# Two tiles of a projection taken from the rows ahead of a norm's root, in a two-layer decoder step on one core

## The edit

- The first two tiles behind three of the four norms (`rms1` of both layers, `rms0` of the second) are made from the rows times the gain alone, without the root; VectorE multiplies the two results by the root as it takes them out of PSUM (`raw_up`, `raw_keys`, `raw_queries`), where ScalarE copied them before. Their high parts are made by ScalarE and low parts by VectorE while the last tiles ahead of the norm run. The sums of squares go into the middle of the first of these tiles, in two other banks of PSUM. The normalised blocks are made for the third tile.
- The low parts of all eight normalised blocks are made by VectorE; GpSimd made four of them before. This holds at the first norm too.
- GpSimd makes the low part of a weight tile in parts of two blocks (128 x 256) instead of one instruction.
- Some waits and loads are moved: the wait for `iqs`, the first logits of attention, the loads of pages and of `d_eg` in the delta rule, the numbers in the plan of the gates.

```diff
-    spots = [(('att', i), 2) for i in range(18)]
-    spots += [('snew', 16)] + [(('l2', t), 6) for t in range(8)] + [('spT', 6), ('s_new', 4)]
-    spots += [(('prep', c), 4) for c in range(4)] + [(('inv', i), 16) for i in range(5)]
+    spots = [(('att', i), 2 if i else 4) for i in range(18)]
+    spots += [('srep', 6), ('snew', 16)] + [(('l2', t), 6) for t in range(8)] + [('spT', 6), ('s_new', 4)]
+    spots += [(('prep', c), 4) for c in range(4)] + [(('inv', i), 15) for i in range(5)]
     for c in range(5):
         if c == 4:
             spots.append(('s_oT', 4))
-        spots.append((('start', c), 6 if c < 4 else 10))
+        spots.append((('start', c), 6 if c < 4 else 9))
         for s in levels_of(c):
             spots += [(('Y', c, s), 2 if c < 4 else 3), (('T', c, s), 2 if c < 4 else 3)]
...
         def early_back(c):
 
             sp.dma_start(g.d_dec[:, :], chunk_rows(g.scratch_q, c)).then_inc(early_in.sem, early_in.next(by=16))
+
+        def growth_back(c):
+
             if c:
...
-            value_pages(VALUES_FIRST + VALUES_EACH * (c - 1) + VPAGES, VALUES_FIRST + VALUES_EACH * c + VPAGES)
+            first = VALUES_FIRST + VALUES_EACH * (c - 1) + VPAGES
+            value_pages(first, first + 3)
+            if c > 1:
+                growth_back(c - 1)
+            value_pages(first + 3, first + VALUES_EACH)
             if c < 4:
...
-            po.tensor_tensor(split_view(lo, t), tile_of(t), split_view(hi, t).bitcast(F32), ALU.subtract).then_inc(
-                w_lo.sem, w_lo.next(t))
-
-        def input_rest(k):
-
-            po.wait_ge(act_out.sem, act_out.at(('uh', k)))
-            po.tensor_tensor(g.ulo[:, k, :], ux[:, k, :], g.uhi[:, k, :].bitcast(F32), ALU.subtract).then_inc(
-                pool_out.sem, pool_out.next(('u', k)))
...
+            low, high, whole = split_view(lo, t), split_view(hi, t), tile_of(t)
+            n_k = whole.shape[1]
+            for k in range(0, n_k, 2):
+                ks = slice(k, min(k + 2, n_k))
+                part = po.tensor_tensor(low[:, ks], whole[:, ks], high[:, ks].bitcast(F32), ALU.subtract)
+            part.then_inc(w_lo.sem, w_lo.next(t))
...
+        for t in TILES:
             weights(*t)
-            if t == ('up0_1', 0):
-                for k in range(1, KD, 2):
-                    hidden_rest(k)
 
...
+        def sums_by_halves(key, banks, ready, src):
+
+            for half in range(2):
+                pe.wait_ge(banks[half].drained, banks[half].claim(key))
+            ready()
+            for half in range(2):
+                pe.matmul(banks[half].ap[:, 0:HT], ones, src[:, half * HT:half * HT + HT],
+                          start=True, stop=True).then_inc(banks[half].filled, 1)
+
...
+            dense_tile('ik', 1, 'ik', 0, g.uhi, g.ulo, u_ready)
+            dense_tile('iq0', 0, 'iq', 0, g.uhi, g.ulo)
...
+            dense_tile('ik', 1, 'ik', 0, g.uhi, g.ulo, raw_ready, between=lambda k: sums_by_halves(
+                'rms0', X[2:4], squares_summed, g.xsum) if k == 5 else None)
+            dense_tile('iq0', 0, 'iq', 0, g.uhi, g.ulo, used='raw_used')
...
+        dense_tile('iq1', 1, 'iq', 1, g.uhi, g.ulo, u_ready if layer else None, small_turned)
...
-        pe.wait_ge(act_out.sem, act_out.at('iqs'))
...
+            elif (h, k) == (H - 1, 6):
+                logits(0)
...
-                for _ in range(3):
-                    value_page(next(pages))
+                value_page(next(pages))
...
+            for i in pages if c < 4 else ():
+                value_page(i)
...
-        column_sums('rms1', 0, [((lambda: pe.wait_ge(vec_out.sem, vec_out.at('hsquares'))), g.f_sum)])
+
+        def raw_h_ready(k):
+
+            pe.wait_ge(vec_out.sem, vec_out.at(('hraw', k)))
+
+        def hidden_sums(k):
+
+            if k == 5:
+                sums_by_halves('rms1', X[0:2], lambda: pe.wait_ge(vec_out.sem, vec_out.at('hsquares')), g.f_sum)
+        dense_tile(('up', 0, 0, 0), 0, 'up0_0', 0, g.hhi, g.hlo, raw_h_ready, hidden_sums)
+        dense_tile(('up', 0, 0, 1), 1, 'up0_0', 1, g.hhi, g.hlo)
 
 
         for f in range(2):
-            for j in range(FH):
+            for j in range(1 - f, FH):
                 for i in range(2):
                     dense_tile(('up', f, j, i), i, f'up{f}_{j}', i, g.uhi, g.ulo,
-                               h_ready if (f, j, i) == (0, 0, 0) else None)
+                               h_ready if (f, j, i) == (0, 1, 0) else None)
             if f and layer + 1 < DEPTH:
...
+        def raw_high(l, k):
+
+            act(g.uhi[:, k, :], g.x[:, k, :], scale=par('mix', k)).then_inc(act_out.sem, act_out.next(('rawh', l, k)))
...
+            if layer and k < KD - 1:
+                ac.wait_ge(pe_out.sem, pe_out.at(('raw_used', k)))
+            elif layer:
+                ac.wait_ge(PJ[0].filled, PJ[0].at('iq0'))
             act(g.uhi[:, k, :], ux[:, k, :]).then_inc(act_out.sem, act_out.next(('uh', k)))
...
+            act(g.hhi[:, k, :], g.x[:, k, :], scale=par('ffn', k)).then_inc(act_out.sem, act_out.next(('hrawh', k)))
             ac.wait_ge(act_out.sem, act_out.count)
-        rsqrt(g.f_act[:, :], PJ[0], 'rms1', 1.0 / D, 'rstd1')
+        rsqrt_halves(g.f_act[:, :], X[0:2], 'rms1', 1.0 / D, 'rstd1')
...
+        def raw_low(l, k):
+
+            ve.wait_ge(act_out.sem, act_out.at(('rawh', l, k)))
+            stt(g.ulo[:, k, :], g.x[:, k, :], par('mix', k), g.uhi[:, k, :].bitcast(F32), ALU.mult, ALU.subtract).then_inc(
+                    vec_out.sem, vec_out.next(('raw', l, k)))
+            ve.wait_ge(vec_out.sem, vec_out.count)
...
+        def raw_keys():
+
+            ve.wait_ge(PJ[1].filled, PJ[1].at('ik'))
+            for i in range(LAST - 4, LAST):
+                ve.wait_ge(st_ffn[i % 4].sem, st_ffn[i % 4].at(i, layer - 1))
+            x = PJ[1].ap
+            for dst, n in ((g.smallT[:, :], slice(64, 76)), (g.ik[0:64, :], slice(0, 64)), (g.ik[64:P, :], slice(0, 64))):
+                ins = tt(halves(dst), x[n, :, 0:HT], by_rstd0(n), ALU.mult)
+                ins.then_inc(vec_steps.sem, vec_steps.next())
+                ve.wait_ge(vec_steps.sem, vec_steps.count)
+            ve.engine_nop().then_inc(PJ[1].drained, 1)
+
+        def raw_queries():
+
+            ve.wait_ge(PJ[0].filled, PJ[0].at('iq0'))
+            tt(halves(g.iq[:, 0, :]), PJ[0].ap[:, :, 0:HT], by_rstd0(slice(0, P)), ALU.mult).then_inc(PJ[0].drained, 1)
+            ve.wait_ge(PJ[0].drained, PJ[0].at('iq0'))
...
-            tt(ux[:, k, :], ux[:, k, :], g.rstd0[:, :], ALU.mult).then_inc(vec_out.sem, vec_out.next(('uf', k)))
+            if layer:
+                ve.wait_ge(x_kept[k].sem, x_kept[k].at((layer, k), layer - 1))
+                ins = stt(ux[:, k, :], ux[:, k, :], par('mix', k), g.rstd0[:, :], ALU.mult, ALU.mult)
+            else:
+                ins = tt(ux[:, k, :], ux[:, k, :], g.rstd0[:, :], ALU.mult)
+            ins.then_inc(vec_out.sem, vec_out.next(('uf', k)))
             ve.wait_ge(vec_out.sem, vec_out.count)
-            if k % 2:
-                ve.wait_ge(act_out.sem, act_out.at(('uh', k - 1)))
-                tt(g.ulo[:, k - 1, :], ux[:, k - 1, :], g.uhi[:, k - 1, :].bitcast(F32), ALU.subtract).then_inc(
-                        vec_out.sem, vec_out.next(('u', k - 1)))
+            if layer and k == 1:
+                raw_keys()
+            for j in (k - 1, k) if k == KD - 1 else (k - 1,) if k else ():
+                ve.wait_ge(act_out.sem, act_out.at(('uh', j)))
+                tt(g.ulo[:, j, :], ux[:, j, :], g.uhi[:, j, :].bitcast(F32), ALU.subtract).then_inc(
+                        vec_out.sem, vec_out.next(('u', j)))
                 ve.wait_ge(vec_out.sem, vec_out.count)
-
...
-            ts(g.h_gain[:, k, :], g.x[:, k, :], par('ffn', k), None, ALU.mult).then_inc(vec_steps.sem, vec_steps.next())
-            ve.wait_ge(vec_steps.sem, vec_steps.count)
+            ve.wait_ge(act_out.sem, act_out.at(('hrawh', k)))
+            stt(g.hlo[:, k, :], g.x[:, k, :], par('ffn', k), g.hhi[:, k, :].bitcast(F32), ALU.mult, ALU.subtract).then_inc(
+                    vec_out.sem, vec_out.next(('hraw', k)))
+            ve.wait_ge(vec_out.sem, vec_out.count)
...
+        def raw_up(i):
+
+            ve.wait_ge(PJ[i].filled, PJ[i].at(('up', 0, 0, i)))
+            pad, x, r = g.f_pad[i], PJ[i].ap, g.f_act
+            own = lambda ap: ap.rearrange("p (b t) -> p b t", b=DB)
+            for dst, src, by in ((pad[:, 2:2 + HT], x[:, 0, 0:HT], r[:, 0:HT]),
+                                 (pad[:, 2 + HT:2 + SEQ], x[:, 1, 0:SEQ - HT], r[:, HT:SEQ])):
+                tt(dst, src, by, ALU.mult).then_inc(vec_steps.sem, vec_steps.next())
+                ve.wait_ge(vec_steps.sem, vec_steps.count)
+            tt(pad[:, 514:514 + DB * 6].rearrange("p (b w) -> p b w", b=DB)[:, :, 2:6], own(x[:, 1, SEQ - HT:HT]),
+               own(r[:, SEQ:NT]), ALU.mult).then_inc(PJ[i].drained, 1)
+            ve.wait_ge(PJ[i].drained, PJ[i].at(('up', 0, 0, i)))
```

(116 more changed lines are left out.)

52 lines of the change are left out of this document (22 added, 30 removed).

## The computation

```python
def _rms(x, g):
    y = x * lax.rsqrt(jnp.mean(x * x, axis=-1, keepdims=True) + EPS)
    return y * g

def _layer(x, ...):
    u = _rms(x, norm_mix)
    (dn_qkv, dn_z, dn_b, dn_a, r_q, r_k, r_v, r_g,
     a_q, a_k, a_v, i_q, i_k, i_w, gate) = split(u @ w_in)
    # three branches read these columns: gated DeltaNet, retention,
    # sparse attention (an indexer i_q, i_k, i_w picks the keys)
    h = x + (sum of sigmoid(gate_i) * branch_i @ w_branch_i) @ w_o
    a, ffn_conv_new = _causal_conv(_rms(h, norm_ffn) @ w_up, ffn_conv0, ffn_conv_w)
    a_gate, a_val = split(a)
    return h + (silu(a_gate) * a_val) @ w_down
```

## Where the time went without the edit

| | |
|---|---|
| time, median of 3 runs | 2759.83 us (2754.49 to 2760.95) |
| profiled execution | 2748.16 us, its span 2746.4 us |
| TensorE busy | 2599.7 us (95%) |
| VectorE, ScalarE, GpSimd busy | 1491.3, 1130.4, 825.2 us |
| granted TensorE clock, mean | 0.975 |
| longest chain, share of TensorE | 78% |

### One profiled run, no edit

One profiled execution on the slowest core, in us unless ns is written; L12 is line 12 of the kernel. 1 busy time (PEld: TensorE's weight loads), 2 busy tenths in 40 slices (PEclk: granted clock), 3 DMA queues, 4 the chain that ended last, 5 costly groups with the idle time before them and its releaser, 6 DMA issues.

```text
span 2746.4 us, 53043 instructions
## 1 busy us (share of the span) xinstructions
PE 2599.7 (95%) x21242; PEld 2416.2 (88%) x21242; DVE 1491.3 (54%) x2221; ACT 1130.4 (41%) x2221; POOL 825.2 (30%) x378
## 2 busy tenths in 40 slices
PE   6999989999999989999979999999999998999999
PEld 4888978898879989999968889788988898999998
DVE  4386667733336656246335857675423376561662
ACT  4531444452234355245445324445322353552553
POOL 2231311221113444444332223112211143444442
PEclk8999999999999989999989999999999999999999
DMA  6323325546636322332332233353665562223322
GB/s 199 93 79 109 98 89 163 156 153 200 203 109 221 116 71 83 95 93 79 106 89 79 68 104 110 93 171 117 196 198 160 156 228 62 78 74 104 93 69 70
DMA packets 386595, 331.98 MB, mean 121 GB/s; under 512 B 54462, under 2 KB 326560, under 8 KB 385838
## 3 DMA queue, kind: packets, MB, share of 16 engines
q10 hardware_dynamic: 261076, 186.25, 22.8%
q1 hardware_dynamic: 125274, 142.34, 16.9%
HBM read 283.46 MB, written 45.07 MB: 120 GB/s over the span
## 4 chain that ended last, share of the span: by engine, by line
PE 78%; DVE 10%; DMA 4%; ACT 3%; issue 2%; SPq 1%; ACTq 0%; POOL 0%; DVEq 0%
PE big L966 53%; PE aux L1036 3%; PE big L958 3%; PE big L960 3%; PE big L959 3%; DVE mx L2295 2%; PE aux L1323 2%; DMA d_pad<-in_cache_v 1%; DVE sel L2297 1%; PE big L1383 1%; DMA d_conv<-in_cache_v 1%; DVE s_pT L2297 1%; PE big L1300 1%; DMA d_pad<-in_state_dn 1%; DVE h_gain L2834 1%
## 5 line engine op out<-in xcount | busy, mean ns | idle before, releaser
L920 POOL TENSOR_TENSOR w_lo<-w_raw,w_hi 128x1024 fp32r<-128x1024 f32 (+3 forms) x358 | 803.5, 2245 | 1851.0 <-ACT w_hi L1618 1851.0
L966 PE MATMUL big<-uhi,w_hi 128*128 128x272 f32 x3168 | 698.0, 302 | 42.5 <-DVE ulo L2268 16.9
L966 PE MATMUL big<-uhi,w_lo 128*128 128x272 f32 x3168 | 664.6, 292 | 0.0
L966 PE MATMUL big<-ulo,w_hi 128*128 128x272 f32 x3168 | 663.1, 291 | 0.0
L966 PEld LDWEIGHTS big<-uhi,w_hi 128*128 128x128 f32 x3168 | 505.4, 192 | 102.6 <-issue 73.8
L966 PEld LDWEIGHTS big<-ulo,w_hi 128*128 128x128 f32 x3168 | 507.5, 192 | 0.0
L966 PEld LDWEIGHTS big<-uhi,w_lo 128*128 128x128 f32 x3168 | 504.6, 192 | 0.0
L1618 ACT ACTIVATE w_hi<-w_raw 128x1024 fp32r<-128x1024 f32 (+3 forms) x358 | 341.8, 955 | 264.7 <-PE big L966 205.5
L958 PE MATMUL big<-uhi,w_hi 128*128 128x272 f32 x768 | 245.9, 320 | 2.1 <-ACT gate_out L1618 2.1
L960 PE MATMUL big<-uhi,w_lo 128*128 128x272 f32 x768 | 224.8, 293 | 0.0
L959 PE MATMUL big<-ulo,w_hi 128*128 128x272 f32 x768 | 224.6, 293 | 0.0
(11 more groups left out here) (389 smaller groups left out, 3945.6 us busy)
## 6 DMA issues: line engine op xcount, KB each, us to landing
w_raw<-in_w_in ACTq DMA_DIRECT2D x68, 1024.0 KB, 5.5
w_raw<-in_w_up ACTq DMA_DIRECT2D x88, 512.0 KB, 5.0
kpage<-in_cache_k SPq DMA_DIRECT2D x128, 256.0 KB, 2.7
w_raw<-in_w_down ACTq DMA_DIRECT2D x32, 704.0 KB, 4.6
d_conv<-in_cache_v SPq DMA_DIRECT2D x64, 256.0 KB, 3.2
d_pad<-in_cache_v SPq DMA_DIRECT2D x64, 256.0 KB, 3.0
scratch_g<-gate_out ACTq DMA_DIRECT2D x48, 272.0 KB, 2.5
sig<-scratch_g SPq DMA_DIRECT2D x48, 272.0 KB, 3.5
```

Of the source, the lines that this page charges most:

```text
L920: po.tensor_tensor(split_view(lo, t), tile_of(t), split_view(hi, t).bitcast(F32), ALU.subtract).then_inc(w_lo.sem, w_lo.next(t))
L966: mm = pe.matmul(out[:, half, 0:HT], w, x[:, half * HT:half * HT + HT], start=first, stop=last)
```

## Expected

TensorE was taken to bound the kernel, idling at norms: 34 us gained there, 5 from iqs and 4 from value pages, less 2 at the first norm, sum 41 us; 2718 us predicted, range 2700 to 2738 us.

## On the chip

The kernel now needs 2.5% less time.

| | before | changed |
|---|---|---|
| time, median of 4 runs each | 2757.16 us (2750.24 to 2760.95) | 2687.54 us (2680.83 to 2689.50) |
| profiled execution's span | 2746.4 us | 2687.6 us |
| TensorE busy, same 21242 instructions | 2599.7 us | 2578.0 us |
| VectorE busy | 1491.3 us | 1408.0 us |
| GpSimd busy | 825.2 us | 1039.5 us |

The changed kernel is faster: 0.9746 of the time before, 95% interval 0.9718 to 0.9774, or 69.6 us by the medians. Of these, 21.7 us are TensorE's busy time, for the same instructions, and 37.1 us its idle time (146.7 to 109.6 us, span less busy time).

The account below looks back on a forecast made before the run.

Parts of the forecast that it names:

- the term for the parts: GpSimd's subtraction cut in parts: the prediction's sum of 41 us holds no gain for it.
- 34 forecast: At the three norms with raw tiles: 51 us lost, third tiles still 17 us late in all, a gain of 34 us.
- 2 us longer forecast: At the first norm: VectorE's four further low parts cost 2 us.
- 4 us of gain were forecast: Delta rule: the spread loads of value pages give back 4 of 7.0 us of waits.
- 51 us of loss at three norms: Path at both layers' rms1, 17.3 us lost each, and the second layer's rms0, 16.8 us; together about 51 us.
- the longest wait for the sum of squares: Second layer's rms0: 8.4 us of loss, added to half of the 16.9 us for low parts, 16.8 us.
- 5 to 6 were forecast: Third tile behind each norm: still ends late by 5 to 6 us, held by VectorE's multiplications and low parts.
- the forecast's way to a slower kernel: GpSimd's cut costs more per tile, VectorE waits oftener, third tiles start late; about 2775 us, slower with chance 0.03.
- The row that told it: One VectorE operation beside GpSimd took 2.16 us, 1.57 until GpSimd's ended; read as about 0.6 us free.
- TensorE's slow restart: Around the first rms1 the granted clock is 0.69, so part of the 17.3 us loss is a slow restart.
- 5 us, for both layers: The moved wait for iqs gives back 5 of its 6.5 us.

## Review

### Why the kernel is 70 us faster and not 41

The main cause of the measured 69.6 us is two things of nearly equal size. The raw tiles (the two tiles made without the root) behind three norms give about 33 us: without them the changed kernel took 2719.0 us, 36.8 us below before; in the traces 24 us of this stand at the norms themselves. GpSimd's subtraction in parts gives about 30 us: with it whole the changed kernel took 2715.7 us, 40.0 us below before, and the parts alone, put into the kernel before, took 26.3 us off (17 to 32). The moved waits give 18.0 us on top of these, and 8.5 us when alone.

The forecast was 41 us, with the direction right and the time 12 us below its range. The step that failed is the term for the parts: the sum put them at nothing, and they gave 26 to 30 us. All the rest of the change together, the kernel with whole instructions, gave 40.0 us where the sum had 41. That this agrees to 1 us is luck in part. In its trace the three norms are 31.3 us shorter (34 forecast) and the first norm 2.2 us shorter (2 us longer forecast), but the delta rule, for whose loads 4 us of gain were forecast, is 5.2 and 3.8 us longer in the two layers, and the projections with retention, which the forecast left out, are about 7 and 6 us shorter.

The three amounts on top of the rest (32.8, 29.6, 18.0) sum to 80 us and not to 70. Each is known to about 13 us, so this does not show that the parts of the change help one another: with the raw tiles out, the other three together gave 36.8 us, and the parts and the moves alone gave 26.3 and 8.5, together 34.8.

Point by point:

- The norms. The forecast took 51 us of loss at three norms, of which 17 would stay, a gain of 34; the traces show 33.8 us less in those stretches. For the second layer's `rms0` it counted the longest wait for the sum of squares, 8.4 us; that wait stands at the first norm, is 8.4 us in the changed kernel too, and the second layer's was 2.5 us. At the first layer's `rms1` the two raw tiles and the sums between them run from 949.5 to 962.4 us without a wait worth naming; the third tile then waits for VectorE block by block, in the changed kernel (start, length, engine, idle time before it):

```profile
964.59 1.14 DVE L2944 SCALAR_TENSOR_TENSOR h_gain<-x,par,f_act 128x544 f32<-128x544 f32 x1
...
965.76 1.13 DVE L2949 TENSOR_TENSOR ulo<-h_gain,uhi 128x544 fp32r<-128x544 f32 x1
...
966.95 0.52 PE L949 MATMUL big<-uhi,w_hi 128*128 128x272 f32 x2 [1.32 <-DVE ulo L2949]
...
969.28 0.52 PE L949 MATMUL big<-uhi,w_hi 128*128 128x272 f32 x2 [1.32 <-DVE ulo L2949]
```

  It ends 4.3 us late, and two waits for the banks behind it add 3.1 us, so 7.4 us stay at this norm where 5 to 6 were forecast. The size came out through another composition, though, and so by luck in part: without the raw tiles the three stretches were already 9.9 us shorter, by the rest of the change, and the raw tiles brought the other 23.9.
- VectorE's low parts. The forecast counted it as 2 us lost at the first norm that VectorE makes all eight low parts of the rows. That step was wrong in sign. Before, GpSimd made half of these low parts at 1.34 us each, and VectorE's multiplication next to it was held meanwhile: a pair of them took 2.66 us. With VectorE making all eight, a multiplication and a low part take about 1.5 us together, and the chain of eight blocks lasts 12.2 us where it lasted 14.2 (in the kernel without raw tiles). The first norm, up to the end of the tile `iq1`, took 66.5 us in the changed kernel instead of 70.6; with GpSimd's subtraction whole it took 68.4 us, so about 2 of these 4 us are the low parts'. The Trainium skill, "GPSIMD Engine Reference", section "Engine selection", has GpSimd about twice as slow as VectorE for an elementwise operation with two inputs; the trace agrees, 1.34 to 1.35 us against 0.72.
- GpSimd in parts. This is the step that failed: the sum gave the parts nothing, and the forecast's way to a slower kernel even took them for a cost. They do cost GpSimd (825 to 1040 us busy, at 39% of the span), but GpSimd is off the path. What counts is how long one instruction of it keeps VectorE waiting: the longest addition or product on 128 x 544 took 2.93 us before, 1.83 us with parts of four blocks, 1.32 us with parts of two, and the changed kernel took 2715.7, 2706.5 and 2687.5 us with whole tiles, parts of four and parts of two. The row that told it was known ahead, an addition of 2.16 us that ended 0.6 us behind GpSimd's; it was used as a cost of one place and not followed to the other places where the path runs through VectorE. The Trainium skill, page "SBUF", section "Who interferes with whom", has it that VectorE operations with two inputs in SBUF share a read port with GpSimd and that the holder keeps it for the whole instruction; the traces agree, since a product beginning 0.06 us into a GpSimd instruction of 2.41 us took 2.93 us, and VectorE's additions from PSUM took 0.72 us on the mean before and after. Where the gain of the parts lies is traced for about half of the 18 us between the traces of before and of the parts alone, at the `wo` tiles (4.6 us over both layers), the first norm and the two `rms1` (4.4 us); that the rest comes by the same way, and by the clock that follows a wait, is argued.
- The clock. The forecast took TensorE's slow restart into account at the three norms and nowhere else. Over the trace the same matmuls were busy for 21.7 us less, at a mean granted clock of 0.986 instead of 0.975. At the `wo` tiles a wait of 1.99 us was followed by a stretch at the lower level (1.2 instead of 2.4 GHz), and without the wait there was none: 51.85 became 49.41 us. It does not follow each time: with whole instructions put back, the second layer's `wo` tiles started behind the same wait of 1.99 us at a granted clock of 1.00. In one execution this part is uneven: in the changed kernel the projections with retention took 244.74 us in the first layer and 238.52 us in the second, for the same work at a granted clock of 0.97 and 1.00, so a stage's share of the gain is known to some 6 us only.
- The wait for `iqs`. The forecast counted 5 us, for both layers, for moving this wait of TensorE for ScalarE; it gave about 2.8. TensorE takes the next tile at once, and then waits at the sums of the decays (3.7 us for `gate`, where the wait for `iqs` was 6.5). The first layer's stretch from the end of `iq1` to the end of the third tile behind it (length, busy time and instructions of each engine, granted clock), before:

```profile
70.56:98.74 28.18, 24.94 (x174) 22.90 (x174) 9.17 (x13) 16.82 (x38) 7.12 (x3) 0.94 0.38 103
```

In the kernel before with the moves alone, at the same granted clock, it is 1.4 us shorter, and the second layer's is as long as this one:

```profile
70.44:97.21 26.77, 24.93 (x173) 22.93 (x174) 7.74 (x13) 16.83 (x38) 7.13 (x3) 0.94 0.40 109
```

  In the changed kernel TensorE's idle time in it is shorter too (1.9 instead of 3.2 us), but a lower granted clock took as much, and it is as long as before:

```profile
66.46:94.59 28.13, 26.27 (x174) 24.15 (x174) 7.07 (x13) 16.84 (x38) 8.66 (x12) 0.88 0.38 103
```

- The other moves. The forecast had 4 us for the value pages. TensorE's waits for them fell by 7.1 us (12.3 to 5.2), but its wait for ScalarE at the gates grew by 9.3 (2.1 to 11.4 us; 14.4 beside whole instructions). The delta rule with the branch products became 3.1 and 4.1 us shorter in the two layers of the changed kernel, and 6.5 and 5.8 us longer when the moves stood alone, without the parts. That the parts make this difference by shortening the wait at the gates was not tried by itself.

What stays open: where the rest of the parts' gain lies, what the moves give beside the rest (8.5 us alone and 18.0 on top, which the times do not tell apart), and the raw tiles by themselves, without the parts and the moves, which were not run.

### What to carry to other kernels

An engine that is off the path can still hold one that is on it: look for VectorE operations of one shape whose durations scatter (0.72 to 2.93 us here) and see which GpSimd instruction they end behind; cutting that instruction may cost GpSimd a quarter more and still pay. A norm's root can be applied to the result of the product behind it, which keeps TensorE at work and at its clock while the root is made; price the gap with the restart, and let the tile behind bear the chain that is left. When a wait is moved, ask what the next wait on the same engine is: here of 6.5 us of waits about 2.8 came back, and the rest was handed on.

### What the runs showed of the hardware

The cut costs little by itself: four parts of 128 x 256, undisturbed, took 2.81 us together, where one instruction of 128 x 1024 took 2.36 to 2.41 us. Beside VectorE the parts were themselves held, as the two engines took turns, so that a part took 857 ns on the mean over the whole changed kernel instead of 0.70 us; in order of time, the changed kernel behind the branch products:

```profile
895.22 11.72 POOL L931 TENSOR_TENSOR w_lo<-w_raw,w_hi 128x256 fp32r<-128x256 f32 x12 [1.52 <-ACT w_hi L1639]
...
897.95 0.90 DVE L2892 TENSOR_TENSOR m<-m,sig 128x544 f32<-128x544 f32 x1
...
898.96 1.07 DVE L2876 TENSOR_TENSOR ulo<-m,uhi 128x544 fp32r<-128x544 f32 x1
```

Twelve parts in a row took 0.98 us each here, and no operation of VectorE on 128 x 544 between them took more than 1.1 us.
